# Forming the second modulation on TensorE between the first projections, and adding the first output half into x early

## What was changed

The tiles of the second modulation move ahead, two behind each of the 16 tiles of the hyena and mixer projections. Behind the products of each such tile TensorE multiplies silu(c), copied into 32 columns, with the two modulation tiles, in 32-column groups of the array, into a bank of its own (7 for the first half of the parts, 6 for the second), as it already does for the first modulation (`first_rows`, L1073). The two rows are copied out by ScalarE, turned by eight transposes and get their bias on VectorE before the attention. The other products up to there rotate through six banks instead of eight (before: seven in the filters, then eight). In the attention no engine forms modulation terms, and `take_out` multiplies each first output half by g1 and adds it into x instead of copying it. The zeros for the results are written after all loads ahead of the experts are queued, and VectorE waits for them ahead of the norm.

```diff
@@ STREAM
-    ("hyena", 6), ("mixers", 10), ("values", 4),
-    ("mod2", 36),
+    *((name, n) for i in range(16) for name, n in ((f"first_{i}", 1), (f"mod2_{i}", 2))), ("values", 4), ("out_1", 4),
@@ plan
-    r["hy"] = b.many(3)
-    r["c_sum"], = b.many(1)
+    first_six = tuple(range(6))
+    def six(n):
+        return b.many(n, first_six)
+    r["hy"] = six(3)
+    r["c_sum"], = six(1)
...
-    for name, n in (("ak", 4), ("rope", 4), ("bq", 2), ("bk", 4), ("pool", 2), ("v", NKT),
-                    ("pool_w", 2)):
-        r[name] = b.many(n)
+    r["mod2_rows"] = [b.take(7)]
+    r["hy_i", 1] = six(2)
+    for name, n in (("ak", 4), ("rope", 4), ("bq", 2), ("bk", 4), ("pool", 2)):
+        r[name] = six(n)
+    r["mod2_rows"].append(b.take(6))
+    r["v"] = six(NKT)
+    r["mod2"], r["pool_w"] = six(2), six(2)
@@ gpsimd
-            for j in range(1, 32, 2):
...
-                if k == 0:
-                    pool.tensor_scalar(acc2[:, part], w, silu_c[:, k, 0:1], None, ALU.mult).then_inc(mod_added, 1)
-                else:
-                    pool.tensor_scalar(mod_term, w, silu_c[:, k, 0:1], None, ALU.mult).then_inc(mod_scaled, 1)
-                    pool.wait_ge(mod_scaled, j // 2 - part + 2)
-                    pool.tensor_tensor(acc2[:, part], acc2[:, part], mod_term, ALU.add).then_inc(mod_added, 1)
@@ tensor
+            def second_rows(i):
+                p, k = r["mod2_rows"][i // KT], i % KT
+                if k == 0:
+                    fill(p)
+                for part in range(2):
+                    w = weights(f"mod2_{i}", part)
+                    for half in range(2):
+                        o = 32 * (2 * part + half)
+                        m = pe.matmul(ps[o:o + 32, p.bank, :], silu_w[:, k, :], w[:, 512 * half:512 * (half + 1)], start=(k == 0),
+                                      stop=(k == KT - 1), skip_group_check=True)
+                        if half == 0:
+                            begin(m)
+                if k == KT - 1:
+                    finish(p, m)
@@ tensor, hyena and projections (the same behind every linear of tiles 0 to 15)
-                    linear(k8(weights("hyena", i)), h1, [r["hy"][i]], [(C, S)],
+                    linear(first_tile(i), h1, [r["hy"][i]], [(C, S)],
                            before=(lambda k: pe.wait_ge(h_ready, k + 1)) if i == 0 else None)
+                    second_rows(i)
...
+                for i, p in enumerate(r["mod2"]):
+                    fill(p)
+                    read(pe, r["mod2_rows"][i])
+                    for j in range(4):
+                        m = pe.transpose(ps[:, p.bank, j * P:(j + 1) * P], mod2_rows[:, i, j * P:(j + 1) * P], ident)
+                    finish(p, m)
                 for i in range(2):
                     p = r["pool_w"][i]
@@ tensor, behind the attention
-                modulation_2(0, (0,))
-                tile_no[0] += 36
+                tile_no[0] += 4
                 feature_major(ST - 1)
...
-                modulation_2(1, (2,))
                 summed_square(sq_2, [r["ms_2"]], [(0, S)], 1)
-                modulation_2(2, (1,))
...
-                modulation_2(3, (3,))
                 ranks()
@@ scalar
+                copy(r["mod2_rows"][0], mod2_rows[:, 0], bank(r["mod2_rows"][0]))
...
+                copy(r["mod2_rows"][1], mod2_rows[:, 1], bank(r["mod2_rows"][1]))
@@ vector
+                for i, p in enumerate(r["mod2"]):
+                    ready(dve, p)
+                    turned = ps[:, p.bank, :].rearrange("p (j g w) -> p g j w", j=4, g=4)[:, :, :, 0:1]
+                    add = par("ada_b")[:, 16 + 16 * i:32 + 16 * i].rearrange("p (g j) -> p g j", g=4).unsqueeze(3)
+                    tt_(mod2[:, 16 * i:16 * i + 16].rearrange("p (g j) -> p g j", g=4).unsqueeze(3), turned, add, ALU.add)\
+                        .then_inc(bank_free[p.bank], 1)
...
-                    dve.tensor_copy(part_out[m], bank(p)).then_inc(bank_free[p.bank], 1)
+                    read(dve, r["mod2"][0])
+                    xm = x[:, m, META:T2]
+                    stt(xm, bank(p), mod2[:, m:m + 1], xm, ALU.mult, ALU.add).then_inc(bank_free[p.bank], 1)
...
-                    mod2_term(2 * s)
...
-                    link(stt(xi, part_out[i], mod2[:, i:i + 1], xi, ALU.mult, ALU.add))
                     ready(dve, p)
                     stt(xi, bank(p), mod2[:, i:i + 1], xi, ALU.mult, ALU.add).then_inc(bank_free[p.bank], 1)
...
-                modulation_2(2, (1,))
+                dve.wait_ge(results_zeroed, 16 * 2 * ST)
```

More of the change, by code:

```diff
@@ L198, in plan @@
     r["f_spec"] += b.many(2, first_seven)
-    r["hy"] = b.many(3)
-    r["c_sum"], = b.many(1)
[L202 to L213, removed]
-    for name, n in (("ak", 4), ("rope", 4), ("bq", 2), ("bk", 4), ("pool", 2), ("v", NKT),
-                    ("pool_w", 2)):
-        r[name] = b.many(n)
+    first_six = tuple(range(6))
[3 more added lines that the diff above has]
+    r["c_sum"], = six(1)
+    r["hy_t", 0] = six(4)
+    r["hy"] += six(1)
+    r["ms_c"], = six(1)
+    r["hy_f", 0] = six(4)
+    r["hy"] += six(1)
+    r["hy_i", 0] = six(2)
+    r["hy"] += six(1)
+    r["hy_t", 1] = six(4)
+    r["aq"] = six(1)
+    r["hy_f", 1] = six(4)
+    r["aq"] += six(1)
+    r["mod2_rows"] = [b.take(7)]
[5 more added lines that the diff above has]
+    r["mod2"], r["pool_w"] = six(2), six(2)
     def scores(s, kind):
@@ L244, in plan @@
     weighed(len(STEPS) - 1, "B")
-    r["mod2"] = [b.take(0)]
     r["OT", ST - 1] = [b.take(5), b.take(6)]
@@ L248, in plan @@
     r["w_out"] = b.many(8)
-    r["mod2"] += b.many(1)
     r["ms_2"], = b.many(1)
-    r["mod2"] += b.many(1)
     r["router"], = b.many(1)
@@ L368 @@
 MIXED_2 = MIXED_1 + 4
[L371 to L378, removed]
 def out_1_at(m):
-    return START["mod2"] + 9 * (m // 2)
+    return START["out_1"] + m // 2
 def two_blocks(nc, d):
@@ L470, in two_blocks @@
         spec_e = piece(arena, 17656, 2, 2, 2, 256)
-        silu_w = piece(arena, 19704, KT, 32)
+        silu_w = piece(arena, 16912, KT, 32)
+        mod2_rows = piece(arena, 8192, 2, S)
         mod_rows = arena[:, 19960:19960 + S]
@@ L494, in two_blocks @@
         skipped = hy[:, 0:2]
-        half_skip = piece(arena, 16908, 2, 2)
+        half_skip = piece(arena, 17168, 2, 2)
         bias = piece(arena, 17656, HEADS, 15, GRID)
@@ L511, in two_blocks @@
         o_sq = arena[:, 13824:13824 + 256]
-        part_out = [arena[:, a:a + S] for a in [14080 + S * m for m in range(6)] + [21496, 21496 + S]]
-        acc2 = piece(h_flat, 2 * D, 4, TILE)
-        mod_term = h_flat[:, 0:D]
         pool_u = piece(arena, 9216, 2, S + 16)
@@ L623, in two_blocks @@
         begun = sem("tile_begun")
-        mod_read = sem("modulation_tiles_read")
-        mod_scaled, mod_added = sem("pool_modulation_scaled"), sem("pool_modulation_added")
         done = sem("products_done")
@@ L746, in _ @@
         def _(sp):
-            first_end = START["hyena"]
-            mod2, mod2_end = START["mod2"], START["mod2"] + 36
+            first_end, out_1 = START["first_0"], START["out_1"]
             def read_by(t):
-                if t < mod2:
+                if t < out_1:
                     return begun, t + 2
[L754 to L760, removed]
+                if t < out_1 + 4:
+                    return done, r["out_1", 2 * (t - out_1) + 1].order + 1
+                return begun, t - 4 + 3
             def load(n):
@@ L790, in _ @@
                 load(n)
[L791 to L797, removed]
+            stream(first_end + RING, before)
+            sp.wait_ge(zero_set, 1)
+            for i in range(2 * ST):
+                sp.dma_start(results[i * P:(i + 1) * P, :], zeros).then_inc(results_zeroed, 16)
             slots = [(before + i) % RING for i in range(EXPERT_TILES)]
@@ L865, in _ @@
                 pool.dma_start(to, d[name]).then_inc(att_in, 16)
-            pool.wait_ge(silu_ready, 1)
-            ready(pool, r["scores", 0, "A"])
-            for j in range(1, 32, 2):
[L870 to L873, removed]
-                if k == 0:
-                    pool.tensor_scalar(acc2[:, part], w, silu_c[:, k, 0:1], None, ALU.mult).then_inc(mod_added, 1)
-                else:
-                    pool.tensor_scalar(mod_term, w, silu_c[:, k, 0:1], None, ALU.mult).then_inc(mod_scaled, 1)
-                    pool.wait_ge(mod_scaled, j // 2 - part + 2)
-                    pool.tensor_tensor(acc2[:, part], acc2[:, part], mod_term, ALU.add).then_inc(mod_added, 1)
-                pool.wait_ge(mod_added, j // 2 + 1)
             def waited(before):
@@ L1094, in sum_groups, with first_tile @@
                 finish(p, pe.matmul(bank(p, n), ones, rows_, start=True, stop=True))
+            def first_tile(i):
+                return k8(weights(f"first_{i}", 0))
+            def second_rows(i):
[12 more added lines that the diff above has]
+                    finish(p, m)
             def dft_tile(name):
@@ L1124, in tile @@
```

(36 more changed lines are left out.)

## What the kernel has to compute

```python
def trunk_layer(xc, xl, c, c_ctx, lp, router_w, router_b, li, need_ctx):
    mod_l = jnp.split(jax.nn.silu(c) @ lp['ada_w'] + lp['ada_b'], 6, axis=-1)
    ...
    sh1_l, sc1_l, g1_l, sh2_l, sc2_l, g2_l = [m[:, None, :] for m in mod_l]
    hl = rmsnorm(xl, lp['norm1_g']) * (1.0 + sc1_l) + sh1_l
    ...
    aq_l, ak_l, av_l, bq_l, bk_l, bv_l, pool_l, hy_l = split_cols(hl @ lp['w_in'])
    ...
    a_c, a_l = diff_attention(...)
    b_c, b_l = neighbourhood_attention(...)
    p_l = pool_mix(pool_l, lp['pool_w'], lp['pool_scale'])
    h_l = hyena_mix(hy_l, lp['hy_short_w'], lp['hy_short_b'], filt_l, lp['hy_skip'])
    xl = xl + g1_l * (jnp.concatenate([a_l, b_l, p_l, h_l], axis=-1) @ lp['w_out'])
    ...
    hl2 = rmsnorm(xl, lp['norm2_g']) * (1.0 + sc2_l) + sh2_l
    y = moe(hl2.reshape(B * S, D), router_w, router_b, lp['moe_w1'], lp['moe_w3'], lp['moe_w2'])
    xl = xl + g2_l * y.reshape(B, S, D)
```

## Where the time went without the edit

| | |
|---|---|
| median of three runs | 2429.75 us (2429.59 to 2430.27) |
| the profiled execution | 2430.29 us, its span 2428.4 us |
| TensorE matmuls (PE) busy | 2296.2 us, 95% |
| VectorE (DVE) busy | 950.8 us, 39% |
| ScalarE (ACT) busy | 529.4 us, 22% |
| GpSimd (POOL) busy | 187.9 us, 8% |
| share of TensorE in the chain that ended last | 87% |
| mean granted TensorE clock | 0.97 |
| moved by DMA | 298.02 MB, mean 123 GB/s |

### Its profile

One profiled execution on the slowest core, in us unless ns is written; L12 is line 12 of the kernel. 1 busy time (PEld: TensorE's weight loads), 2 busy tenths in 40 slices (PEclk: granted clock), 3 DMA queues, 4 the chain that ended last, 5 costly groups with the idle time before them and its releaser, 6 DMA issues.

```text
span 2428.4 us, 28708 instructions
## 1 busy us (share of the span) xinstructions
PE 2296.2 (95%) x10070; PEld 1621.4 (67%) x10071; DVE 950.8 (39%) x1775; ACT 529.4 (22%) x1101; POOL 187.9 (8%) x181
## 2 busy tenths in 40 slices
PE   8999999867799898999999999999999999999999
PEld 2554566422333377678888888566676788888888
DVE  5532566430000135725335432444244434335421
ACT  3200465411111144522111100131231212111100
POOL 0000435011111100000000002202010000000000
PEclk9999999878899999989999999999999999999999
DMA  9221152659786931012222221312112122222230
GB/s 345 85 98 33 48 203 107 240 187 378 271 341 244 354 124 53 27 53 78 87 85 81 77 97 59 131 43 86 61 59 79 35 104 79 87 88 87 77 120 19
DMA packets 81023, 298.02 MB, mean 123 GB/s; under 512 B 8990, under 2 KB 8990, under 8 KB 80431
## 3 DMA queue, kind: packets, MB, share of 16 engines
q1 hardware_dynamic: 75102, 271.26, 31.6%
q0 software_dynamic: 5840, 25.67, 2.9%
HBM read 282.73 MB, written 14.16 MB: 122 GB/s over the span
## 4 chain that ended last, share of the span: by engine, by line
PE 87%; DVE 4%; ACT 2%; issue 2%; SPq 2%; DMA 2%; DVEq 0%; POOL 0%; ACTq 0%; POOLq 0%
PE products L1606 41%; PE products L992 8%; PE products L1436 6%; PE products L1216 6%; PE products L1511 3%; PE products L1454 3%; PE products L1770 2%; PE products L1267 2%; PE products L1688 2%; PE products L1345 1%; PE products L1561 1%; PE products L1280 1%; PE products L1235 1%; PE products L1256 1%; DMA weights_and_work<-in_experts 1%
## 5 line engine op out<-in xcount | busy, mean ns | idle before, releaser
L1606 PE MATMUL products<-normed,weights_and_work 128*128 128x264 f32 (+1 forms) x1520 | 348.7, 384 | 0.0
L1606 PEld LDWEIGHTS products<-normed,weights_and_work 128*128 128x128 f32 x1520 | 288.1, 190 | 50.7 <-issue 5.3
L1436 PE MATMUL products<-weights_and_work 128*64 128x512 f32 x768 | 181.3, 633 | 48.8 <-DMA weights_and_work<-in_experts 48.1
L1861 ACT ACTIVATE weights_and_work<-products 128x256 f32<-128x256 f32 (+3 forms) x221 | 95.6, 452 | 407.4 <-PE products L1606 156.4
L1606 PE MATMUL products<-weights_and_work,mixed 128*128 128x256 f32 (+1 forms) x800 | 182.3, 382 | 0.8 <-ACT weights_and_work L1861 0.8
L1436 PEld LDWEIGHTS products<-weights_and_work 128*64 128x64 f32 x768 | 65.6, 146 | 162.9 <-issue 161.2
L1606 PEld LDWEIGHTS products<-weights_and_work,mixed 128*128 128x128 f32 x800 | 151.8, 190 | 24.4 <-ACT weights_and_work L1861 1.6
L1606 PE MATMUL products<-weights_and_work 128*128 128x256 f32 (+1 forms) x672 | 151.0, 385 | 7.2 <-DVE residual L3238 5.2
L1606 PE MATMUL products<-weights_and_work,normed 128*128 128x264 f32 (+1 forms) x704 | 155.6, 382 | 0.0
L1606 PE MATMUL products<-normed,mixed 128*128 128x264 f32 (+1 forms) x672 | 154.1, 382 | 0.0
L1606 PEld LDWEIGHTS products<-weights_and_work 128*128 128x128 f32 x672 | 128.8, 192 | 28.1 <-issue 7.3
(11 more groups left out here) (562 smaller groups left out, 2959.4 us busy)
## 6 DMA issues: line engine op xcount, KB each, us to landing
weights_and_work<-in_weights SPq DMA_DIRECT2D x301, 512.0 KB, 4.3
weights_and_work<-in_experts SPq DMA_DIRECT2D x192, 512.0 KB, 5.4
results<-normed SPq DMA_DIRECT2D x8, 512.0 KB, 7.1
residual<-in_x POOLq DMA_DIRECT2D x1, 2048.0 KB, 15.3
weights_and_work<-in_dft_half POOLq DMA_DIRECT2D x1, 2048.0 KB, 14.1
token_rows<-mixed SPq DMA_DIRECT2D x4, 512.0 KB, 3.1
normed<-results SPq DMA_DIRECT2D x4, 512.0 KB, 6.8
mixed<-results SPq DMA_DIRECT2D x4, 512.0 KB, 7.3
```

The costliest lines, as they stand in the source:

```text
L1436: m = pe.matmul(ps[UNIT * b:UNIT * (b + 1), side, :], job_t[:, k, UNIT * b:UNIT * (b + 1)], expert_w[b][:, s, at:at + 512], start=(k == 0) ...
L1606: m = pe.matmul(bank(p, n), left(k), right(k), start=(fresh and k == 0), stop=(k == kt - 1), skip_group_check=True)
L1861: act.activation(out, src, ACT.Copy, scale=scale).then_inc(bank_free[p.bank], 1)
```

## A guess before measuring

TensorE, busy throughout the projections, was taken as the limit there, so added work lengthens the kernel in full. The terms +15 +0.9 +0.8 -3 -1 gave about +12.5 us: 2442 us, between 2433 and 2449 us.

## Timing with the edit

| | before | after |
|---|---|---|
| median | 2429.93 us (6 runs, 2428.0 to 2430.6) | 2452.19 us (6 runs, 2446.8 to 2462.4) |
| ratio | | 1.01, 95% interval 1.0076 to 1.0125 |
| profiled execution, its span | 2430.29 us, 2428.4 us | 2449.69 us, 2447.8 us |
| PE, DVE, POOL busy | 2296.2, 950.8, 187.9 us | 2309.7, 916.3, 105.0 us |

The account below looks back on a forecast made before the run.

Parts of the forecast that it names:

- The sets: In the projections, 16 sets of eight instructions for the second modulation at 0.93 us each add about 15 us on TensorE.
- The bank rotation: Six banks instead of eight put the last pooling product in a bank the first scores use; estimated wait 0.8 us.
- The transposes of the finished modulation: Eight transposes at the end of the projections cost twice the 0.44 us of four, 0.9 us.
- The attention: VectorE and GpSimd lose their accumulation there; of some 6 us of TensorE idle time, 3 us come back.
- the transfers had room for the moved tiles: The tiles are the same, only earlier, and the transfers have room; no cost was added for them.
- Behind the attention: Ahead of the router, 3.22 us of column sums that turned the old accumulator go; about 1 us gained.
- adding the first half early: Beside the second output half it shortens VectorE's work, which isn't last there; no gain was counted.
- The rival in which all the old column sums had been on the path: All 6 us idle and 12.9 us of column sums go: 2427 us, not slower; chance of faster 0.04.

## Afterwards

### Why the prediction was wrong

The direction was right, the size wasn't: +12.5 us was forecast, within 2433 to 2449 us, and the kernel takes 2452.2 us, +22.3.

- **Main cause of the measured time: the work put on TensorE where it was the limit.** The 16 sets of small matmuls, two modulation tiles each, and the rotation of six banks make the projections 18.8 us longer and begin 2.4 us later. The same work on the kernel before, with no tile moved and the accumulation left in the attention, costs 24.2 us (ratio 1.0091, 1.0077 to 1.0105), and running every set twice adds 13.7 us to the stretch, its columns' own time.
- **The sets, forecast at 15 us, were mis-sized.** This was 0.93 a set, halfway between the two cases of the first modulation, a set alone and a set that follows one like it. Here the sets stand singly behind full-width products, where each takes 1.00 us, and the full-width product behind it takes 0.19 us longer. In the stretch of the projections, 16 sets and 14 such returns make 18.7 us, measured 18.8.
- **The bank rotation was looked at in one place only.** That six banks instead of eight make the first scores of the attention wait was forecast at 0.8 us and measured 1.1. The other end was missed: with six banks the first hyena product falls on a bank of the filter spectra, which VectorE reads only behind its last work for the norm; TensorE waits 2.57 us there. With that product in another bank, and the pooling products too, both waits are gone and the stretch up to the scores is 4.0 us shorter; the median fell by 2.4.
- **The transposes of the finished modulation** were forecast at 0.9 us and take 0.87; the stretch with them grew by 1.1, as the return from the last set stands in it.
- **The attention, forecast 3 us shorter, got 1.2 us shorter.** From its third scores on, up to the last weighing, it gained 4.3 us, of an idle time that had been read right (2.9 and 1.8 us in 50 became 1.0 and 1.0). The reason given for it, less work on VectorE and GpSimd, was wrong for the most part: with as much work put back on the two the kernel took 2451.7 us, no slower, and that work cost 0.8 us in its trace. What had cost time were three collisions, in which a small operation of VectorE was held for some 2 us by one of GpSimd: 2.50 instead of 0.43 us twice, each time lengthening the attention by 2.0 us, and 2.20 instead of 0.22 once, for 0.3 us. The start of the attention then gave 3.1 us back in the profiled run, with TensorE's clock at half speed for about 17 us instead of 7. That is in part the luck of this run: in a second trace of the same kernel it was about 10 us, with two short dips later instead, and the whole attention took 172.6 us, 0.8 less than before.
- **That the transfers had room for the moved tiles** held: in the projections TensorE waited for no tile.
- **Behind the attention** 1 us was forecast, at the router, from the column sums that turned the old accumulator; 1.4 us came there. The second half of the output product was 1.4 us shorter too, but by the clock: at full clock it takes 27.8 us before and after, so that adding the first half early gained nothing there, as forecast.
- **Along the chain of waits all this sums to +19.4 us**, the difference of the profiled pair. The median lies 2.5 us above the profiled run. Ten runs of the changed kernel reach from 2446.6 to 2462.4 us, and the mean granted clock falls with the time, from 0.971 to 0.963. In a trace of the kernel with both bank waits removed a wait of 0.8 us in the attention was followed by 24 us at half clock, which cost 10.6 us. No trace of a run over 2460 us of the changed kernel was taken, so that such a stretch explains its longest runs is likely and not shown. Why the clock falls more often than in the kernel before is open: neither the sets alone nor the load on the other engines settled it.
- **The rival in which all the old column sums had been on the path** is refuted: from the end of the output product to the experts, where three quarters of them stood, the time fell by 1.4 us, not by three quarters of 12.9; and the idle time in the attention did not go as a whole either (1.0 us in 50 stayed).

### What to carry to other kernels

Moving work from engines that are half idle to the one that is busy all the time costs its full price there, however cheap the instructions look; what the idle engines get back counts only where they ended a wait. Price an inserted group from a place where it stands between the same neighbours as it will, as the change of array mode was over a quarter of its cost here (0.14 us for going in and 0.19 for coming back, beside 0.86 of work). And when a bank or a buffer is taken out of a rotation, every product gets a new predecessor: look through all of them, not only the last.

### What the runs showed of the hardware

- A set of four 32-column matmuls, eight instructions in the trace, takes 0.86 us in a row of sets, the time of two full-width instructions of 0.43 us: the four column groups run at once. With 8 columns a set takes 0.18 us.
- Going from full-width products to 32-column groups took 0.14 us and coming back 0.19; a product in column groups right behind a set did not pay the 0.14.
- VectorE's TENSOR_TENSOR on 128 x 256, both operands in SBUF, took 0.43 us alone and 2.50 us when it began 0.13 us into a TENSOR_TENSOR of GpSimd. Under a TENSOR_SCALAR of GpSimd of 2.84 us it took 0.43 us when it began 1.20 us into it, while another operation of the kind took 0.84 us instead of 0.42 when it began 0.54 us into one.
- TensorE idle for 0.8 us was once followed by 24 us at the 1.2 GHz level, although it was busy without a gap in them. Before the change it idled 2.7 us within 395 to 405 us, and the granted clock stayed at 1.00 there:

```profile
395.00:400.00 5.00, 4.20 (x25) 2.73 (x24) 2.80 (x2) 2.89 (x6) 4.82 (x3) 1.00 0.26 103
400.00:405.00 5.00, 3.06 (x16) 1.77 (x14) 4.89 (x8) 3.55 (x8) 4.76 (x2) 1.00 0.00 0
```
